# The first projection of a decoder step, multiplied contraction tile by contraction tile

**Trace summary.** The page is one execution under the profiler, slowest core; times in us unless marked ns, Lnnn a source line. Parts: engine busy times, 40 slices in busy tenths (PEclk is TensorE's granted clock), DMA queues, the critical chain, the costliest instruction groups (busy, mean ns, idle before and its releaser), DMA issues.

```text
span 1671.8 us, 22736 instructions; the slowest of 8 cores (1651.8 to 1671.8 us)
## 1 busy us (share of the span) xinstructions
PE 1497.4 (90%) x9873; PEld 1352.7 (81%) x9873; DVE 532.2 (32%) x1017; ACT 437.7 (26%) x720; POOL 291.7 (17%) x92
## 2 busy tenths in 40 slices
PE   2999967979999669799999999999968999998997
PEld 2998945736666549789999999999957898778997
DVE  3012146633556644641111011112364112452012
ACT  1123034542333132332221022222233112132002
POOL 2222210000000002332322233222242212000000
PEclk8999977988999679999999999999988999886999
DMA  7112030030001411111211221111221422532962
GB/s 210 51 39 70 26 108 0 1 81 4 1 1 57 171 70 31 45 55 72 76 53 53 85 76 60 68 60 53 78 88 67 152 77 101 176 121 72 294 198 79
DMA packets 25651, 132.95 MB, mean 80 GB/s; under 512 B 3072, under 2 KB 7433, under 8 KB 14320
## 3 DMA queue, kind: packets, MB, share of 16 engines
q1 hardware_dynamic: 24400, 122.06, 22.2%
q0 software_dynamic: 1152, 9.44, 1.6%
HBM read 128.70 MB, written 2.79 MB: 79 GB/s over the span
## 4 chain that ended last, share of the span: by engine, by line
PE 80%; DVE 9%; ACT 4%; POOL 3%; DMA 2%; issue 2%; SPq 1%; another core or an unknown queue 0%; DVEq 0%; ACTq 0%
PE ps L347 17%; PE ps L349 16%; PE ps L348 16%; PE ps L1977 8%; PE ps L945 4%; PE ps L968 3%; POOL w_lo_t L305 2%; PE ps L956 2%; PE ps L649 2%; PE ps L1782 1%; DMA area<-in_x 1%; ACT w_hi_t L298 1%; PE ps L1763 1%; PE ps L977 1%; DVE area L1258 1%
## 5 line engine op out<-in xcount | busy, mean ns | idle before, releaser
L347 PE MATMUL ps<-xh,w_hi_t 128*128 128x354 f32 (+8 forms) x1144 | 373.0, 326 | 56.6 <-POOL w_lo_t L305 33.2
L305 POOL TENSOR_TENSOR w_lo_t<-ring,w_hi_t 128x2048 fp32r<-128x2048 f32 (+2 forms) x64 | 255.5, 3992 | 759.4 <-ACT w_hi_t L298 759.4
L348 PE MATMUL ps<-xl,w_hi_t 128*128 128x354 f32 (+8 forms) x1144 | 369.9, 323 | 0.0
L349 PE MATMUL ps<-xh,w_lo_t 128*128 128x354 f32 (+8 forms) x1144 | 369.5, 323 | 0.0
L347 PEld LDWEIGHTS ps<-xh,w_hi_t 128*128 128x128 f32 x1144 | 220.6, 193 | 60.9 <-POOL w_lo_t L305 34.7
L348 PEld LDWEIGHTS ps<-xl,w_hi_t 128*128 128x128 f32 x1144 | 220.3, 193 | 0.6 <-issue 0.5
L349 PEld LDWEIGHTS ps<-xh,w_lo_t 128*128 128x128 f32 x1144 | 220.3, 193 | 0.0
L298 ACT CAST w_hi_t<-ring 128x2048 fp32r<-128x2048 f32 (+1 forms) x64 | 113.2, 1768 | 231.3 <-PE ps L349 179.3
L347 PE MATMUL ps<-hh,w_hi_t 128*128 128x354 f32 (+1 forms) x480 | 157.8, 329 | 9.2 <-DVE hl L1514 6.4
L348 PE MATMUL ps<-hl,w_hi_t 128*128 128x354 f32 (+1 forms) x480 | 156.3, 326 | 0.0
L349 PE MATMUL ps<-hh,w_lo_t 128*128 128x354 f32 (+1 forms) x480 | 156.2, 325 | 0.0
(11 more groups left out here) (303 smaller groups left out, 1882.8 us busy)
## 6 DMA issues: line engine op xcount, KB each, us to landing
ring<-in_w_fi SPq DMA_DIRECT2D x36, 1024.0 KB, 5.0
ring<-in_w_l SPq DMA_DIRECT2D x18, 1024.0 KB, 5.6
ring<-in_w_fo SPq DMA_DIRECT2D x24, 704.0 KB, 4.4
area<-in_w_fi SPq DMA_DIRECT2D x8, 1024.0 KB, 15.1
ring<-in_w_a SPq DMA_DIRECT2D x7, 1024.0 KB, 5.0
area<-in_w_fo SPq DMA_DIRECT2D x8, 704.0 KB, 4.4
ring<-in_w_oa SPq DMA_DIRECT2D x4, 1024.0 KB, 7.4
area<-in_xn SPq DMA_DIRECT2D x1, 2820.0 KB, 11.4
```

Source lines behind the costliest of these rows:

```text
L305: pool.tensor_tensor(w_lo_t[:, s % 2, c], raw[:, s % 2, c], f32(w_hi_t[:, s % 2, c]), ALU.subtract).then_inc(w_lo, 1)
L347: pe.matmul(out, lh[k], rh[k], start=(k == 0), stop=False)
L348: pe.matmul(out, lh[k], rl[k], start=False, stop=False)
L349: mm = pe.matmul(out, ll[k], rh[k], start=False, stop=(k == n - 1))
```

**Starting point.**

| what | value |
|---|---|
| device time, median of 3 runs | 1679.39 us (1668.52, 1679.39, 1732.65) |
| profiled execution: its time, which is the span of its slowest core | 1671.8 us |
| spans of the eight cores in that execution | 1651.8 to 1671.8 us |
| TensorE busy with matmuls | 1497.4 us (90%) |
| VectorE, ScalarE, GpSimd busy | 532.2, 437.7, 291.7 us |
| mean granted TensorE clock, slowest core | 0.931 of full speed |
| share of TensorE in the chain that ended last | 80% |

**Task.**

```python
def even_mixer(x, pos, mla_past, s0, w_in, q_norm, w_uq, kv_norm, w_uk, w_uv, w_gate2, b_gate, g_norm, w_out):
    c_q, kv_a, g_q, g_k, g_v, g_lr, g_r = split_cols(x @ w_in, SPLIT_A)   # x: (.., 1024)
    q = (rms_norm(c_q, q_norm) @ w_uq).reshape(b_sz, l_len, MLA_HEADS, MLA_NOPE + MLA_ROPE)
    ...
    c_kv = rms_norm(kv_a[..., :MLA_KV_LORA], kv_norm)
    ...
    log_a = jax.nn.log_sigmoid((g_lr @ w_gate2 + b_gate).astype(F32))
    ...
    o = rms_norm(o, g_norm) * jax.nn.silu(g_r)
```

**Change tried.** x is loaded in four parts by contraction tile (0, 1, 2 to 3, 4 to 7) instead of three column chunks, and VectorE splits it one contraction tile at a time. The first weight slot comes in two transfers (contraction tile 0, then the rest) and is split in three pieces. Its two output tiles are multiplied with the contraction tile as the outer loop, into six accumulators (two tiles by three column chunks). The slots are reordered, so that the first holds two tiles of three column chunks (ckv1, misc) and c_q comes later; the RMS squares, the sums on TensorE and the rest of that chain move back by one slot. The second weight slot is issued after all of x. Semaphores are reused to make room, which is left out here.

```diff
-A_TILES = ("cq0", "cq1", "cq2", "ckv0", "ckv1", "misc", "gk0", "gk1", "gq0", "gq1", "gr0", "gr1", "gr2", "gr3")
+A_TILES = ("ckv1", "misc", "cq2", "ckv0", "gq0", "gq1", "gk0", "gk1", "cq0", "cq1", "gr0", "gr1", "gr2", "gr3")
+A_SLOTS = (2, 1, 4, 3, 0, 5, 6)
+
+W0_PARTS = ((0, 1), (1, 3), (3, 8))
+X_PARTS = ((0, 1), (1, 2), (2, 4), (4, 8))
...
-            for ci, (f, n) in enumerate(CH_ALL):
-                dve.wait_ge(x_in[ci], 16)
-                link("dve", dve, dve.tensor_copy(XH1[:, :, f:f + n], XF[:, :, f:f + n]))
-                dve.tensor_tensor(XL1[:, :, f:f + n], XF[:, :, f:f + n], f32(XH1[:, :, f:f + n]),
-                                  ALU.subtract).then_inc(x_spl, 1)
+            for k in range(KD):
+                for i, (a, _) in enumerate(X_PARTS):
+                    if k == a:
+                        dve.wait_ge(x_in[i], 16)
+                link("dve", dve, dve.tensor_copy(XH1[:, k, 0:T], XF[:, k, :]))
+                dve.tensor_tensor(XL1[:, k, 0:T], XF[:, k, :], f32(XH1[:, k, 0:T]), ALU.subtract).then_inc(x_spl, 1)
...
+        def act_hi_first(act):
+            for i in range(len(W0_PARTS)):
+                src, hi, _ = w0_views(i)
+                act.wait_ge(w_raw[0] if i else w0_in, 16)
+                act.copy(hi, src).then_inc(w_hi if i == len(W0_PARTS) - 1 else w0_hi, 1)
...
+        def pool_lo_first(pool):
+            for i in range(len(W0_PARTS)):
+                src, hi, lo = w0_views(i)
+                last = i == len(W0_PARTS) - 1
+                pool.wait_ge(*((w_hi, 1) if last else (w0_hi, i + 1)))
+                pool.tensor_tensor(lo, src, f32(hi), ALU.subtract).then_inc(w_lo if last else w0_lo, 1)
...
+        def pe_in_first(pe):
+
+            wh, wl = w_tile(S_A, 0, KD), w_tile(S_A, 1, KD)
+            for k in range(KD):
+                pe.wait_ge(x_spl, k + 1)
+                part = next(i for i, (a, b) in enumerate(W0_PARTS) if a <= k < b)
+                pe.wait_ge(*((w_lo, 1) if part == len(W0_PARTS) - 1 else (w0_lo, part + 1)))
+                for m in range(2):
+                    lh, ll = (wh, wl)[m]
+                    for ci in range(3):
+                        (rh, n), (rl, _) = a_in(XH1, m, ci), a_in(XL1, m, ci)
+                        out = ps[:, 3 * m + ci, 0:n]
+                        pe.matmul(out, lh[k], rh[k], start=(k == 0), stop=False)
+                        pe.matmul(out, lh[k], rl[k], start=False, stop=False)
+                        mm = pe.matmul(out, ll[k], rh[k], start=False, stop=(k == KD - 1))
+                        if k == KD - 1:
+                            mm.then_inc(a_ps, 1)
...
-            for c, (f, n) in enumerate(CH_ALL):
-                sp.dma_start(XF[:, :, f:f + n], io["x"][:, :, f:f + n]).then_inc(x_in[c], 16)
-                if c < 2:
-                    sp_w(sp, c)
+            for i, (a, b) in enumerate(X_PARTS):
+                if i < 2:
+                    k = slice(0, 1) if i == 0 else slice(1, KD)
+                    sp.dma_start(by_k(raw[:, 0, :])[:, :, k, :], by_k(SRC[0])[:, :, k, :]).then_inc(w_raw[0] if i else w0_in, 16)
+                sp.dma_start(XF[:, a:b, :], io["x"][:, a:b, :]).then_inc(x_in[i], 16)
+            sp_w(sp, 1)
...
-            for m in range(len(A_TILES)):
+            pe_in_first(pe)
+            for m in range(2, len(A_TILES)):
                 pe_in_a(pe, m)
-                if m == 9:
+                if m == 11:
                     pe_rms(pe)
```

More of the change, by code:

```diff
@@ L235, in build @@
         for j in range(7):
-            SRC.append(io["w_a"][j]); DONE.append((a_ps, A_CNT[2 * j + 1]))
+            SRC.append(io["w_a"][A_SLOTS[j]]); DONE.append((a_ps, A_CNT[2 * j + 1]))
         for j in range(2):
@@ L356, in even @@
             return n + n % 2
-        x_in = [sem(f"x_in{c}") for c in range(3)]
+        x_in = [sem(f"x_in{i}") for i in range(len(X_PARTS))]
+        w0_in, w0_hi, w0_lo = sem("w0_in"), sem("w0_hi"), sem("w0_lo")
         const_in = sem("const_in")
@@ new lines, in by_k, with w0_views @@
+        def by_k(w):
+            return w.rearrange("p (t k c) -> p t k c", t=2, k=KD)
+        def w0_views(i):
+            a, b = W0_PARTS[i]
+            return [by_k(x)[:, :, a:b, :] for x in (raw[:, 0, :], w_hi_t[:, 0, :], w_lo_t[:, 0, :])]
+        def act_hi_first(act):
[3 more added lines that the diff above has]
+                act.copy(hi, src).then_inc(w_hi if i == len(W0_PARTS) - 1 else w0_hi, 1)
@@ L411, in pe_in_a @@
             for ci in range(a_chunks(m)):
-                if m == 0:
-                    pe.wait_ge(x_spl, 3 if ci else 1)
                 (right_h, n), (right_l, _) = a_in(XH1, m, ci), a_in(XL1, m, ci)
@@ L462, in act_rms_squares @@
         def act_rms_squares(act):
-            act.wait_ge(x_spl, 3)
-            act.wait_ge(a_cp[0], a_evicted(4))
-            act.wait_ge(a_cp[1], a_evicted(3))
+            act.wait_ge(x_spl, KD)
+            act.wait_ge(a_cp[0], a_evicted(8))
+            act.wait_ge(a_cp[1], a_evicted(9))
             act.activation(RQ, CQ, ACT.Square).then_inc(rms_sq, 1)
@@ L1333, in build @@
         f_g, f_h = (staged(x, [KF * c for c in NC]) for x in ("f_g", "f_h"))
-        f_hh, f_hl = sem("f_hh"), sem("f_hl")
+        f_hh, f_hl = (Count(x, len(W0_PARTS) - 1) for x in (w0_hi, w0_lo))
         def chunks(n):
@@ L1588, in hidden @@
                         if u < 2:
-                            pe.wait_ge(f_hl, f_pos(KH2 * h + k, c))
+                            pe.wait_ge(*f_hl(f_pos(KH2 * h + k, c)))
                         if h == 1 and u == LN_UNIT + 1 and k == KH2 * 5 // 8:
@@ L1606, in act_ffn @@
                     act.wait_ge(*f_h[0](f_pos(i, c)))
-                    act.copy(hid(hh_, n, c), hidden_tile(HF, i, c)).then_inc(f_hh, 1)
+                    act.copy(hid(hh_, n, c), hidden_tile(HF, i, c)).then_inc(f_hh.sem, 1)
                     if c == 0:
@@ L1631, in dve_ffn @@
                                       ALU.mult).then_inc(f_h[0].sem, 1)
-                    dve.wait_ge(f_hh, f_pos(i, c))
-                    dve.tensor_tensor(hid(hl_, n, c), x, f32(hid(hh_, n, c)), ALU.subtract).then_inc(f_hl, 1)
+                    dve.wait_ge(*f_hh(f_pos(i, c)))
+                    dve.tensor_tensor(hid(hl_, n, c), x, f32(hid(hh_, n, c)), ALU.subtract).then_inc(f_hl.sem, 1)
                 for u in range(len(OUT_UNITS[0])):
@@ L2068, in build @@
         N_CONST = len(consts_in)
-        p_in = [Count(s, 16 * n) for s, n in ((x_in[0], 1), (x_in[1], 1), (x_in[2], 1), (uq_in, 1), (cs_in, 2), (sg_in, 4),
-                                              (mw_in, 1), (late_in, 4), (mask_in, len(Q_TILES)), (const_in, N_CONST))]
+        p_in = [Count(s, 16 * n) for s, n in [(x, 1) for x in x_in] + [(w0_in, 1), (uq_in, 1), (cs_in, 2), (sg_in, 4), (mw_in, 1),
+                                                                        (late_in, 4)]]
         N_OUT = 8 + 4 + 6
         def sp_layer0(sp):
-            for c, (f, n) in enumerate(CH_ALL):
-                sp.dma_start(XF[:, :, f:f + n], io["x"][:, :, f:f + n]).then_inc(x_in[c], 16)
-                if c < 2:
-                    sp_w(sp, c)
+            for i, (a, b) in enumerate(X_PARTS):
[4 more added lines that the diff above has]
+            sp_w(sp, 1)
             for dst, src in consts_in:
@@ L2197, in _ @@
         def _(act):
-            act_hi(act, 0)
+            act_hi_first(act)
             act_hi(act, 1)
@@ L2204, in _ @@
                 act_hi(act, j + 2)
-                if j == 3:
+                if j == 4:
                     act_rms_squares(act)
-                if j == 4:
+                if j == 5:
                     act_rms(act)
@@ L2245, in _ @@
                 evict_a(dve, m, dve.tensor_copy)
-                if m == 7:
-                    dve_rms_sums(dve)
+            dve_rms_sums(dve)
             dve_rms(dve)
@@ L2283, in _ @@
         def _(pool):
-            for s in range(S_OA + 2):
+            pool_lo_first(pool)
+            for s in range(1, S_OA + 2):
                 pool_lo(pool, s)
```

**Estimate beforehand.** TensorE was taken as bound by its inputs in the first 43 us. The gain, 22 - 4 + 2 = 20 us, less 2 for costs, gave 18 to 20 us and a forecast of 1658 us, range 1645 to 1674.

**Outcome.** The edit saved 1.3% of the run time.

The changed kernel took 1654.99 us (median of 5, lowest 1653.18) against 1679.39 us for the kernel before (median of 5, lowest 1667.37). The ratio is 0.9874, with a 95% interval of 0.9827 to 0.9921: 1.26% faster, or 21 us (13 to 29). The ratio leaves disturbed executions out, so it is not the quotient of the medians.

The account below looks back on a forecast made before the run.

Parts of the forecast that it names:

- the gain of the first stage moves the end one for one: Up to the RMS sums: TensorE has hardly a gap after 37.22 us, so work finished before then shortens the kernel equally.
- x would land 3.7 us or more sooner, without the second slot ahead of it: Loads at the start: without 1.05 MB ahead, the last part of x lands between about 23 and 26.5 us, not 30.21.
- the first slot ends at 36 to 39 us, paced by the splits of the last four tiles: First weight slot: tile 4 of x is ready at 25 to 28 us, and its four last tiles take 11 us.
- one cold start: At 37.22 us in the kernel before: TensorE resumes at half clock and loses 2 us, counted as gain for the change.
- the first slot gains 20 us: First weight slot: 22 us of warm work done, against some 4 before plus 2 lost cold; 20 us, plus or minus 2.
- VectorE's wait for GpSimd and the later RMS sums take 2 us of it: First stage: a copy may wait for GpSimd, and RMS sums between two Silu groups want more table loads; 2 us off.
- two table loads: At the moved RMS sums: coming between two Silu groups, they were expected to want two more table loads.
- the gaps could keep TensorE at half clock through all eight tiles: First slot: half clock throughout (40 us), with GpSimd and VectorE blocking each other and late RMS stalls, ends near 1684 us.

**Why the prediction was right, and which terms were off.**

**The main cause.** TensorE used to stand idle until the first weight residual was ready at 22.6 us and, after 24 matmuls, for another 7.4 us until the last of x was split. With the change it begins at 9.25 us and multiplies each contraction tile while the next ones arrive. The projection ends 16.3 us sooner in the mean of eight cores (152.6 in place of 168.8 us, by the start of the split that waits for it). With the loads, the splits and the tile order of the change, but the six accumulators filled one after the other, it ended at 169.9 us and the kernel took 1674.8 us, as before the change within 0.6%. With the new order of multiplication, but no split of x before all of it had landed, the projection ended at 164.2 us. So it is the two together, work beside the arriving x in an order that can use each piece, that bring the gain; neither alone, nor the order of the loads alone (164.0 us), brought more than 4.8 us.

**That the gain of the first stage moves the end one for one** held where the clock stayed up. In the first trace the 16.3 us at the end of the projection are 16.9 at 712 us and 16.8 at 1390 us. In a second trace of the same kernel four cores ran the stage behind the projection at a granted clock of 0.81, where the other four had 1.00: at the last split of a weight slot, near 1400 us, these four were 2.7 us ahead of the kernel before and the others 16.0. The forecast had no term for that.

**That x would land 3.7 us or more sooner, without the second slot ahead of it,** held as a number, but only in part for the reason given: 24.3 in place of 30.2 us, within the stated 23 to 26.5. With only that slot moved behind x, the copy of the last part began at 27.1 us in the mean of the cores, against 29.4 before and 23.8 in the changed kernel, so the slot brings 2.4 of 5.6 us. The rest comes with the other changes of the loads, for which the forecast had no term. By itself the moved slot is the small part of the gain: the projection ended at 164.0 us, 4.8 us sooner.

**That the first slot ends at 36 to 39 us, paced by the splits of the last four tiles,** was a little early, and the pace is another one. On the slowest core it ended at 39.28 us. The fifth contraction tile was split at 26.3 us, as forecast, but TensorE came to it only at 27.1, since it was still busy with earlier ones: from 16.92 us on, where the second tile was ready, it had one gap of 0.60 us. So from there it was TensorE's own work, 2.9 us for 18 matmuls at full rate, and not the arrival of the last part of x, that set the end. Two thirds of the second tile ran at half rate as well (one 386-column matmul in 0.32 us in place of 0.18 until 21.3 us; the granted clock is recorded at half from 17.99 to 21.40 us, behind the wait of 2.19 us that ended at 16.92). The forecast had put one cold start on the kernel before alone.

**That the first slot gains 20 us** was mis-sized: it gained about 17 (9.9 us sooner, and 48 matmuls more done, which at 65 in 10 us are 7.4). The sum had compared the work done by about 37 us, where TensorE went on before; that the slot ended at 39.3 took 2 us. And it was read from one core: on the slowest core of the trace before, and on the same core after, the mark of the first slot's end (ScalarE's split that waits for it) went from 51.3 to 40.4 us, which is 1 us more gain than in the mean (49.3 to 39.4).

**That VectorE's wait for GpSimd and the later RMS sums take 2 us of it** was about right in size, and came in part at another place. The wait came as forecast at the last contraction tile, as a copy of 5.10 us, but TensorE lost only 0.60 us to it. It lost so little because 18 matmuls stand beside each contraction tile: with four accumulators, 12 matmuls to a tile, it lost 3.80 us and the projection ended at 161.0 us. The RMS sums cost 3.0 us of waiting in place of 2.7. Not two table loads were added but one (ScalarE has three instructions more, 723 in place of 720, and two of them are pieces of the first slot's split), and TensorE was at work during it. What was not forecast is a wait for GpSimd at the second contraction tile, behind the residual of the first slot: that copy took 2.07 us in place of 0.70, and TensorE, which had nothing else to do, lost about 1.4 us to it. Together that is 0.6, 1.4 and 0.3, or some 2.3 us.

**The time** of 1658 us came out at 1655, but not by the sum as it stands, and so in part by luck: 18 to 20 us were forecast for the stage, 16.3 came, and the interval of the measured 21 us (13 to 29) holds both. What lies between 16.3 and 21 is left open. One part of it can be seen: the cores do not end alike. In the trace after, from the last split of a weight slot to the end, six cores take 244 to 247 us and two take 258; before, four of eight took 258. Two cores fewer with some 13 us more are 3.3 us of the mean span, which fell by 19.7 us where the last split shows 16.8. Which cores have the long end is not the change's doing as far as the runs show: the changed kernel, run again, had four of eight too, and the fastest cores of its executions gained 15.1 us.

**That the gaps could keep TensorE at half clock through all eight tiles,** the strongest way to a slower kernel, did not come true with 18 matmuls to a tile: on the slowest core full rate came at 21.3 us and stayed to the end of the slot. With the six accumulators filled one after the other, so that 3 matmuls stood beside each arriving tile, it did: each group began anew with 0.69 and 0.53 us, after waits of 0.5 to 6.3 us, and none reached full rate before 39.5 us. The Trainium skill, "TensorE: Matmul & The Clock Gate", section "HAM oscillation — how this bites in real kernels", describes this: where the work on one contraction tile is shorter than the wait for the next, the clock drops for every tile. The runs agree in the main, at 26.8 us of waits with 3 matmuls to a tile against 12.0 us with 18; but four of the seven waits between tiles were only 0.5 us, shorter than the work of a tile, and the groups behind them ran at half rate too. For products of few rows the Trainium skill advises in the same section to finish all contraction tiles of one output tile before waiting for data, or to pad the rows; here, with 1,025 tokens and x arriving by contraction tile, that order lost the whole gain.

**What to carry to other kernels.**

At the start of a kernel, ask how many matmuls can be done with the piece of data that lands first. If the inputs arrive by contraction tile, make that the outer loop over as many accumulators as there is room for, and put the output tiles with most columns there: six accumulators covered a 5 us delay of a split nearly whole, four did not. Loads cut finer, or moved, bring little until the loop order can use them (here 4.8 of 16.3 us for the moved slot alone, and nothing for all the new loads and splits in the old order of multiplication). And measure the stage on all cores at a mark close behind it: the mean at the end of the projection repeated within 0.2 us in two traces of the same kernel, where the last mark, near 1400 us, differed by 7.4 us and the times of whole runs spread by over 10.

**What was not expected of the hardware.**

- VectorE's copy of 128x1025 elements took 0.70 us alone, and 5.10, 5.05 and 4.99 us in three kernels when it was issued just after GpSimd had begun a subtraction of 5.1 to 5.3 us. The Trainium skill, "SBUF — State Buffer", section "Who interferes with whom", says that a VectorE copy in a mode that uses the ports shared with GpSimd and a GpSimd instruction exclude each other: whoever issues first holds the ports for the whole instruction. The traces agree: the copy ends 0.55 us after GpSimd does (35.01 and 34.46 us). On one core of the second trace of the changed kernel the copy was issued 0.04 us ahead of GpSimd and took 0.69 us; VectorE's own subtraction right behind it then took 5.51 us in place of 1.23, so the contraction tile was no sooner split.
- The end of the kernel has two lengths, in the kernel before and after alike, 243 to 247 or 258 us from the last split of a weight slot. The windows of the same 30 us on core 0 and core 1 of the kernel after show where they part:

```profile
1420.00:1450.00 30.00, 28.37 (x173) 21.80 (x173) 21.21 (x42) 13.51 (x17) 0.00 (x0) 0.94 0.99 331
```

```profile
1420.00:1450.00 30.00, 28.47 (x109) 20.88 (x108) 16.59 (x30) 9.94 (x13) 0.00 (x0) 0.63 0.98 312
```

At a granted clock of 0.63 core 1 gets 109 matmuls done where core 0 gets 173 done, and TensorE looks equally busy on both. The trace records half clock from 1427.7 to 1455.0 us on core 1, and from 1425.2 to 1428.6 us on core 0; counted by the same matmul, core 1 falls 10 of its 13 us behind in that stretch. What makes the clock fall on one core and not on the other was not found.
- The granted clock of a window reads 1.00 in the first 30 us of the kernel before, while 386-column matmuls follow each other in 0.32 us there, and in 0.18 us from 28.8 us on. At the very start the spacing of the matmuls tells the rate, not that column.
